# Two modulation matrices land outside the weight ring, and norm statistics are kept on four partition groups

## The edit

Sixteen tiles (modulation matrices 0 and 1) leave the ring. They are issued one after another at the start, into buffers that are not yet in use, each pair with a semaphore of its own; the ring begins with the tiles of the mixer's input product. TensorE multiplies matrix 0, spreads the first norm's result, turns row 0, multiplies matrix 1 and turns row 1.

For the norms, the products that sum the squares take 32 columns of the constant matrix, and 96 tokens go to each group of 32 partitions, so the statistics stand as 128 x 96 in place of 128 x 384. Root and reciprocal run on that, and four products, each with 32 rows of contraction, spread the result over all partitions of four banks, from where VectorE reads it. The gated MLP's four groups and the key norms of the four head pairs are put on four partition groups in the same manner, with 384 and 385 columns. The convolution's layer norm has the variance treated so, its last modulation step now stands ahead of the last mean, and the product behind it uses seven banks before one is used again, in place of four.

```diff
--- before.py
+++ after.py
...
-STREAM = [("mod0", DC), ("mod1", DC), ("in", IN_CH)] + [("mod%d" % _k, DC) for _k in range(2, 10)] + [
+HEAD_T = 2 * DC
+STREAM = [("in", IN_CH)] + [("mod%d" % _k, DC) for _k in range(2, 10)] + [
     ("out", 8), ("peer0", SEQ_TILES), ("pw1", 16), ("mod10", DC), ("mod11", DC), ("pw2", 8), ("peer1", SEQ_TILES)]
 POS, _at = {}, 0
 for _part, _n in STREAM:
...
 N_DENSE0 = POS["peer0"]
 N_DENSE = POS["peer1"] - SEQ_TILES
-T_Q0, T_PW1, T_Q1 = N_DENSE0, N_DENSE0 + 16, N_DENSE + 16
+T_Q0, T_PW1, T_Q1 = HEAD_T + N_DENSE0, HEAD_T + N_DENSE0 + 16, HEAD_T + N_DENSE + 16
 EARLY = 2
...
         gated = sb("gated", 2 * QW)
-        bank = [ctx.enter_context(nc.psum_tensor("bank%d" % i, [P, 512], F32)) for i in range(8)]
+        halves = [ctx.enter_context(nc.psum_tensor("banks%d" % i, [P, 4 * 512], F32)) for i in range(2)]
+        bank = [halves[i // 4][:, i % 4 * 512:i % 4 * 512 + 512] for i in range(8)]
+        spread_ln, spread = (a[:, :].rearrange("p (g t) -> p g t", g=4)[:, :, 0:TQ] for a in halves)
+        def quarters(a):
+            return a.rearrange("p (g t) -> p g t", g=4)
         def sm(name, a=0, b=None):
             buf, at = (small, SM) if name in SM else (smallm, MX)
...
         nil = sm("zeros").bitcast(BF16)
+        def head_tile(i):
+            if i < 4:
+                return smallm[:, i * D:(i + 1) * D]
+            if i < 7:
+                return h_sb[:, (i - 4) * D:(i - 3) * D]
+            if i == 7:
+                return ar(3072 + 2 * T, D)
+            return ar(ZP + A_CH * (TS + 2) + (i - 8) * D, D)
+        assert ZP + A_CH * (TS + 2) + DC * D <= IN_AT
         def mod_bank(k):
             return bank[2 + k if k < 2 else 7 if k < 10 else (5, 2)[k - 10]]
+        def pw2_bank(m):
+            return bank[(4, 5, 6, 0, 1, 2, 3, 4)[m]]
         def half_bank(p):
             return bank[4 + p if p < 3 else 0]
+        def spread_bank(g):
+            return bank[4 + g if g < 3 else 3]
         def norm_bufs(which):
...
             for c in (0, 4):
                 sp.dma_start(x3[:, c:c + 4], xd[:, c:c + 4]).then_inc(s_x, 16)
+            for i in range(HEAD_T):
+                sp.dma_start(head_tile(i), w_tiles[i]).then_inc(head_land[i // 2], 16)
             half = NMIXER // 2
             for n in range(N_DENSE0):
-                load(n, w_tiles[n])
+                load(n, w_tiles[HEAD_T + n])
                 if n == POS["in"] + 4:
                     sp.dma_start(smallm[:, 0:half], mixer_d[:, 0:half]).then_inc(s_mixer, 16)
...
             pool.memset(zp[:, :, TS + 1:TS + 2], 0.0).then_inc(pool_init, 1)
-            pool.memset(epsb[:, 0:1], EPS).then_inc(pool_init, 1)
-            pool.memset(epsb[:, 1:2], LN_EPS).then_inc(pool_init, 1)
+            pool.memset(epsb[:, 0:1], EPS * (32.0 / D) ** 2).then_inc(pool_init, 1)
+            pool.memset(epsb[:, 1:2], LN_EPS / 16).then_inc(pool_init, 1)
             pool.memset(epsb[:, 2:3], GN_EPS).then_inc(pool_init, 1)
+            pool.memset(epsb[:, 3:4], LN_EPS * (32.0 / D) ** 2).then_inc(pool_init, 1)
             def rests(l):
...
             def mod_evac(k):
-                act.wait_ge(dense_used, dense(POS["mod%d" % k] + 7))
-                if k >= 2:
+                if k < 2:
+                    act.wait_ge(head_rows, k + 1)
+                else:
+                    act.wait_ge(dense_used, dense(POS["mod%d" % k] + 7))
                     act.wait_ge(row_mm, k - 1)
...
                     act.activation(sq3[:, c, :], x3[:, c, :], ACT.Square).then_inc(sq_ready, 1)
                 act.wait_ge(ss_ready, u + 1)
-                act.activation(root, bank[0][:, 0:T], ACT.Sqrt, bias=epsb[:, 0:1]).then_inc(rt_ready, 1)
+                act.activation(root[:, 0:TQ], bank[0][:, 0:TQ], ACT.Sqrt, bias=epsb[:, 0:1], scale=(32.0 / D) ** 2)\
+                   .then_inc(rt_ready, 1)
                 if (l, which) == (0, 0):
                     mod_evac(0)
                     mod_evac(1)
                 if which < 2:
-                    act.wait_ge(mod_ready, 2 * l + which + 1)
                     if (l, which) == (0, 0):
                         for m in range(IN_SPLIT):
                             in_round(m)
+                    act.wait_ge(mod_ready, 2 * l + which + 1)
                     if which == 1 and l == 0:
                         act.wait_ge(s_out, 32)
                     if which == 1:
...
                 act.wait_ge(st_in, g + 1)
                 act.activation(gs[:, g, :], gc[:, g, :], ACT.Square).then_inc(act_ready, 1)
-            for g in range(4):
-                act.wait_ge(st_mm, 4 + g + 1)
-                act.activation(gs[:, g, :], half_bank(g)[:, 0:T], ACT.Sqrt, bias=epsb[:, 1:2]).then_inc(st_rt, 1)
+            act.wait_ge(st_mm, 8)
+            act.activation(gs[:, 0, :], bank[4][:, 0:T], ACT.Sqrt, bias=epsb[:, 1:2], scale=1.0 / 16).then_inc(st_rt, 1)
             for g in range(4):
                 act.wait_ge(gm_t, g + 1)
                 act.activation(gtok[:, g * T:(g + 1) * T], bank[g][:, 0:T], ACT.Copy).then_inc(gm_te, 1)
...
-            for p in range(4):
-                act.wait_ge(kk_ss, p + 1)
-                act.activation(tmp1[:, p, :], bank[p][:, 0:TS], ACT.Sqrt).then_inc(kk_rt, 1)
+            act.wait_ge(kk_ss, 4)
+            act.activation(tmp1[:, 0, :], bank[4][:, 0:TS], ACT.Sqrt).then_inc(kk_rt, 1)
             for d in range(2):
                 if d == 1:
                     act.wait_ge(rw_mm, RW_AT[(0, "Y", 3)] + 1)
                 else:
-                    act.wait_ge(lw_sum, 1)
+                    act.wait_ge(kk_spread, 4)
                 for p in range(4):
                     act.wait_ge(lw_mm, 8 * d + 2 * p + 1)
                     act.activation(tmp1[:, p, :], bank[p][:, 0:TS], ACT.Sigmoid,
...
             mod_evac(10)
+            mod_evac(11)
             for c in range(DC):
                 act.wait_ge(st_in, 6 + c)
                 act.activation(acq[:, c, :], accs[:, c, :], ACT.Square).then_inc(act_ready, 1)
             act.wait_ge(st_mm, 18)
-            act.activation(lroot, bank[5][:, 0:T], ACT.Sqrt, bias=epsb[:, 1:2]).then_inc(st_rt, 1)
-            mod_evac(11)
+            act.activation(lroot[:, 0:TQ], bank[5][:, 0:TQ], ACT.Sqrt, bias=epsb[:, 3:4], scale=(32.0 / D) ** 2)\
+               .then_inc(st_rt, 1)
             for c in range(DC):
                 act.wait_ge(st_in, 14 + c)
                 act.activation(h3[:, c, :], accs[:, c, :], ACT.Silu, scale=sm("lnc_g", c, c + 1),
...
                     act.wait_ge(res_done, DC + m - 1)
-                act.activation(pw2t[:, m % 2, :], bank[m % 4][:, 0:T], ACT.Identity,
+                act.activation(pw2t[:, m % 2, :], pw2_bank(m)[:, 0:T], ACT.Identity,
                                bias=sm("b_pw2", m, m + 1)).then_inc(pw2_ev, 1)
             norm_act(1, 1, res_done, lambda c: DC + c + 1)
             peer_act(1)
...
                     pe.wait_ge(sq_ready, DC * u + c + 1)
-                    mm = pe.matmul(bank[0][:, 0:T], sm("mean_d"), sq3[:, c, :], start=(c == 0), stop=(c == DC - 1))
+                    for g in range(4):
+                        mm = pe.matmul(bank[0][32 * g:32 * g + 32, 0:TQ], sm("mean_d", 0, 32),
+                                       sq3[:, c, TQ * g:TQ * g + TQ], start=(c == 0), stop=(c == DC - 1),
+                                       skip_group_check=True)
                 mm.then_inc(ss_ready, 1)
+            def norm_spread(which=0):
+                rstd = norm_bufs(which)[3]
+                u = norm_n[0]
+                pe.wait_ge(rs_ready, u)
+                for g in range(4):
+                    mm = pe.matmul(bank[4 + g][:, 0:TQ], sm("mean_d")[32 * g:32 * g + 32],
+                                   rstd[32 * g:32 * g + 32, 0:TQ], start=True, stop=True)
+                mm.then_inc(rs_spread, 1)
             def linear(n, out, rhs, ready=None, before=0):
...
+            def head_mod_rows(k):
+                pe.matmul(mod_bank(k)[:, :], nil[:, 0:P], nil.unsqueeze(1).to_broadcast([P, 2, 2 * P]),
+                          start=True, stop=True)
+                for c in range(DC):
+                    if c % 2 == 0:
+                        pe.wait_ge(head_land[(DC * k + c) // 2], 32)
+                    for hf in range(2):
+                        g = 32 * (hf + 2 * (c % 2))
+                        mm = pe.matmul(mod_bank(k)[g:g + 2, :], sil3[:, c, :],
+                                       head_tile(DC * k + c)[:, hf * 512:(hf + 1) * 512],
+                                       start=False, stop=True, skip_group_check=True)
+                mm.then_inc(head_rows, 1)
             def mod_turn(k):
                 pe.wait_ge(row_ready, k + 1)
                 if k >= 1:
...
             norm_pe()
-            mod_rows(0)
-            mod_rows(1)
+            head_mod_rows(0)
+            norm_spread()
             mod_turn(0)
+            head_mod_rows(1)
             mod_turn(1)
             for m in range(IN_CH):
```

(120 more changed lines are left out.)

## The computation

```python
def _rmsnorm(x, g):
    xf = x.astype(jnp.float32)
    y = xf * lax.rsqrt(jnp.mean(xf * xf, axis=-1, keepdims=True) + EPS)
    return (y * g.astype(jnp.float32)).astype(x.dtype)

def _layernorm(x, g, b, eps=LN_EPS):
    xf = x.astype(jnp.float32)
    m = jnp.mean(xf, axis=-1, keepdims=True)
    v = jnp.mean(jnp.square(xf - m), axis=-1, keepdims=True)
    return ((xf - m) * lax.rsqrt(v + eps) * g.astype(jnp.float32) + b.astype(jnp.float32)).astype(x.dtype)

def _modulation(cvec, w, b):
    return (jax.nn.silu(cvec) @ w + b)[:, None, :]

def _rwkv7_bidir(za, s0, i, p):
    ...
    kk = hs(k * p['k_k'][i])
    kk = kk / jnp.maximum(jnp.sqrt(jnp.sum(kk * kk, axis=-1, keepdims=True)), 1e-12)
    ...

def _chunk_gmlp(u, vb, i, p):
    n, T, _ = u.shape
    vb = _layernorm(vb.reshape(n, T, H_B, GD_B), ...)
    ...
    return u * sp.reshape(n, T, B_W)

def _conformer_conv(h, i, p, seg_len):
    ...
    z = _layernorm(zr.reshape(n, T, D), p['lnc_g'][i], p['lnc_b'][i])
    return jax.nn.silu(z) @ p['w_pw2'][i] + p['b_pw2'][i]

def _layer(x, mod, l, p, s0, seg_len):
    sh1, sc1, gt1, sh2, sc2, gt2 = jnp.split(mod.astype(x.dtype), 6, axis=-1)
    h = _rmsnorm(x, p['norm1'][l]) * (1 + sc1) + sh1
    s_fin = None
    if l % 2 == 0:
        y, s_fin = _mixer_ab(h, l // 2, p, s0)
    else:
        y = _conformer_conv(h, l // 2, p, seg_len)
    x = x + gt1 * y
    h = _rmsnorm(x, p['norm2'][l]) * (1 + sc2) + sh2
    x = x + gt2 * _peer(h, l, p)
    return x, s_fin
```

## Baseline

| | before |
|---|---|
| median of 3 runs | 3327.87 us |
| the profiled execution: time | 3333.64 us |
| the profiled execution: span | 3331.8 us |
| TensorE busy | 3171.1 us (95%) |
| VectorE busy | 2135.0 us (64%) |
| ScalarE busy | 1055.3 us (32%) |
| GpSimd busy | 350.1 us (11%) |
| expert products, L1230 and L1312, on the chain that ended last | 36% and 32% of the span |
| first norm's multiplications begin at | 53.74 us |
| VectorE reciprocals: 128x384, 128x1540 | 2.5 us, 9.8 us |
| reading from memory | 369.53 MB, 111 GB/s over the span |

### Profiler output for the unedited kernel

How to read it: one execution, slowest core, us unless ns; L and a number is a source line. 1 busy time by engine, 2 the same in 40 slices (tenths; PEclk the granted TensorE clock), 3 DMA queues, 4 the chain that set the end, 5 groups by cost and what they waited for, 6 DMA issues and landing times.

```text
span 3331.8 us, 64343 instructions
## 1 busy us (share of the span) xinstructions
PE 3171.1 (95%) x24070; PEld 2700.8 (81%) x24070; DVE 2135.0 (64%) x4255; ACT 1055.3 (32%) x1573; POOL 350.1 (11%) x162
## 2 busy tenths in 40 slices
PE   6979898999999999999999998999999999999998
PEld 3938684999998888888877545999988888887876
DVE  1654434696766767777853773895767776777843
ACT  2332121433233333332333223333233333332333
POOL 2500000554000000000000002562000000000000
PEclk7969799999999999999999998999999999999999
DMA  5451411334333333333333142343333333333331
GB/s 189 144 178 37 145 54 55 107 121 125 105 107 118 120 120 114 123 116 111 109 114 107 57 145 75 116 127 114 107 108 123 116 120 120 114 123 103 107 121 69
DMA packets 103840, 373.20 MB, mean 112 GB/s; under 512 B 12321, under 2 KB 14369, under 8 KB 103457
## 3 DMA queue, kind: packets, MB, share of 16 engines
q1 hardware_dynamic: 103712, 371.41, 35.6%
HBM read 369.53 MB, written 1.84 MB: 111 GB/s over the span
## 4 chain that ended last, share of the span: by engine, by line
PE 91%; DVE 4%; DMA 2%; ACT 1%; issue 1%; POOL 0%; SPq 0%; DVEq 0%; ACTq 0%
PE bank L1230 36%; PE bank L1312 32%; PE bank L942 4%; PE bank L1177 4%; PE bank L999 3%; PE bank L1289 2%; DMA ring<-in_w_tiles 2%; PE bank L1304 1%; PE bank L965 1%; PE bank L1367 1%; PE bank L933 1%; PE bank L981 1%; PE bank L1240 1%; DVE gated L1439 0%; PE bank L1207 0%
## 5 line engine op out<-in xcount | busy, mean ns | idle before, releaser
L1230 PE MATMUL bank<-h_parts,split 128*128 128x384 f32 x6912 | 1273.1, 340 | 21.9 <-POOL h_parts L598 19.8
L1230 PEld LDWEIGHTS bank<-h_parts,split 128*128 128x128 f32 x6912 | 1201.4, 189 | 29.4 <-issue 17.3
L1312 PE MATMUL bank<-split,coef_parts 128*128 128x512 f32 x4608 | 1103.3, 395 | 10.6 <-DVE coef_parts L1788 10.5
L644 ACT ACTIVATE split<-ring 128x1024 fp32r<-128x1024 f32 x544 | 576.1, 1060 | 1365.5 <-PE bank L1312 694.6
L1312 PEld LDWEIGHTS bank<-split,coef_parts 128*128 128x128 f32 x4608 | 853.8, 189 | 184.1 <-DVE coef_parts L1788 11.0
L1781 DVE TENSOR_TENSOR split<-ring,split 128x1024 fp32r<-128x1024 f32 x440 | 536.6, 1220 | 139.8 <-ACT split L644 139.5
L591 POOL TENSOR_TENSOR split<-ring,split 128x1024 fp32r<-128x1024 f32 x104 | 262.6, 2529 | 799.2 <-ACT split L644 799.2
L1788 DVE TENSOR_TENSOR coef_parts<-gated,coef_parts 128x384 fp32r<-128x384 f32 x256 | 141.9, 555 | 278.8 <-ACT coef_parts L829 278.8
L1758 DVE TENSOR_TENSOR hot_i<-iota_h,routes_t 128x1536 f16<-128x1536 f16 x256 | 243.7, 952 | 10.3 <-ACT gated L804 10.3
L1829 DVE SCALAR_TENSOR_TENSOR gated<-bank,gated 128x384 f32 (+1 forms) x128 | 71.4, 558 | 144.0 <-PE bank L1289 144.0
L1772 DVE TENSOR_TENSOR hot_g<-hot_j,gate_t 128x384 f16<-128x384 f16 x512 | 158.4, 351 | 0.3
(11 more groups left out here) (244 smaller groups left out, 2473.5 us busy)
## 6 DMA issues: line engine op xcount, KB each, us to landing
ring<-in_e_u SPq DMA_DIRECT2D x256, 512.0 KB, 3.6
ring<-in_e_v SPq DMA_DIRECT2D x256, 512.0 KB, 3.5
ring<-in_w_tiles SPq DMA_DIRECT2D x183, 512.0 KB, 3.7
x_sb<-in_x_t SPq DMA_DIRECT2D x2, 768.0 KB, 7.1
y_t<-gated SPq DMA_DIRECT2D x4, 384.0 KB, 2.5
smallm<-in_mixer SPq DMA_DIRECT2D x1, 1375.5 KB, 8.2
smallm<-in_mixer SPq DMA_DIRECT2D x1, 1375.0 KB, 6.5
small<-in_small SPq DMA_DIRECT2D x1, 738.0 KB, 4.6
```

The source lines that it names most:

```text
L644: act.activation(split[:, 2 * p_ * D:(2 * p_ + 1) * D], ring[:, r * D:(r + 1) * D], ACT.Copy)\
L1230: mm = pe.matmul(out, part(e, x, c * P, (c + 1) * P), hp4[:, y, c, :], start=(c == 0 and x == 0 and y == 0), stop=(c == DC - 1 and x == 1))
L1312: mm = pe.matmul(bank[2 * b + hf][:, :], cp4[:, sl, x, b * P:(b + 1) * P], part(e, y, hf * 512, (hf + 1) * 512), start=False, stop=True, s ...
```

## Expected

TensorE is busy 95% of the span, but the change touches the serial glue between its long stretches. Savings summed as 17 + 3 - 1 + 15 + 2 = 36 us, all on the chain setting the end: 3292 us, range 3281 to 3305.

## Measured

The kernel now needs 1.1% less time.

The changed kernel took 3290.95 us, the median of 4 runs (3283.84 to 3294.9), against 3327.95 us before (4 runs). The ratio is 0.9889, with a 95% interval of 0.9869 to 0.9909: 37 us less, of which the interval leaves 30 to 44.

What follows compares the result with a forecast made beforehand.

Steps and rivals of the forecast that it cites:

- The start: Kernel's start: sixteen modulation tiles issued together land near 29 us, normalisation begins near 37 us instead of 53.7, 17 us saved.
- The later norms: Four norms after the first: square sums save 2.5 us, reciprocal 1.9, root 0.3, spreading costs 0.9; 3.8 us each, 15 total.
- The key norms: Reciprocal falls from 9.8 to about 2.5 us, but products come behind it and ring slots free later; 3 us saved.
- The gated MLP: Three reciprocals go, but a later first group delays a ring release; 1 us lost.
- The convolution's layer norm: A modulation step now stands ahead of its last mean; 2 us gained.
- a way to a slower kernel: Small packed products cost as much per record as large, slower ring releases eat mixer gains; 3340 us, chance of slower 0.01.

## Review

### Why the prediction was right in its total, and wrong in two of its steps

The forecast was 3292 us (3281 to 3305) and the kernel took 3290.95 us. The main cause of the 37 us is twofold. Moving the sixteen head tiles (modulation matrices 0 and 1) out of the ring, with nothing else, saved 14 us (3316.17 us against 3330.63 us, ratio 0.996, 0.9946 to 0.9974); the packed statistics of the five RMS norms, with nothing else, saved 27 us (3303.59 us, ratio 0.9918, 0.9899 to 0.9937). Against them stands a loss of 8 us at the key norms. In what follows, the lead at a point is how much earlier the same work comes than in the kernel before, and the ring is the four slots through which the weight tiles stream.

The total agreed by luck: the key norms, booked as a gain of 3 us, lost 8, the convolution's layer norm gave nothing in place of 2, and terms that were too small and stretches at a higher clock made up for both.

- **The start: 17 us forecast.** The forecast, with the tiles issued together outside the ring, had them landed near 29 us, and the first multiplication near 37 us in place of 53.7. The trace has 30.7 and 35.9 us: right in mechanism, 17.8 us. In its size there is some luck: the tiles landed late by 1.7 us, and the last turn, forecast at 3.5 us, took 1.96 at a granted clock of 1.00. With the same start but the key norms as before, that turn took 3.59 us, and the first multiplication came at 37.5 us. Missing was that the multiplications behind it also go faster, so that the input product led by 20.8 us. The tiles alone give 17.2 us there. Of the rest, 3.65 us, 1.5 are the first multiplication, which comes earlier since the reciprocal is off the path, and 2.2 come from reading the inverse root in PSUM. With it copied to SBUF first, the multiplications that meet GpSimd took 1.37 us in place of 0.54, and the product began 2.8 us later, 0.6 of it the copy. The Trainium skill says in "SBUF — State Buffer", section "Who interferes with whom", that a VectorE instruction with two SBUF inputs contends with a GpSimd instruction that reads SBUF, and one with at most one such input does not; by that rule, this trace agrees.
- **The later norms: 3.8 us each forecast, 15 in all.** The mechanism held, the size was too small: 6.9, 5.0, 4.8 and 4.7 us, 21.4 in all. The forecast took 2.5 us off the square sums, which went from 6.08 to 2.54 us in themselves (3.5 us), and paid 0.9 us for the spreading, which took 0.48 us and a short wait. It also had no term for the faster multiplications: in the two norms ahead of the expert blocks, the way from the first multiplication to the block's first product went from 16.0 to 14.0 us, 2.0 us of the 6.9 and of the 4.8. About 1 us of the 5.0 is not the norm's: with the head tiles moved and all norms as before, that stretch was 1.0 us shorter too. Where 64 records stand for 16, each takes 0.04 us in place of 0.38. "TensorEngine Tiling (Array Packing)" in the Trainium skill, section "Theoretical Speedup", gives up to 4 times for a dimension of 32 or less; the trace has 2.4 times for the sums of the last norm, at a granted clock of 0.87 before and 0.58 after. What ends the wait for the root there is now its table: 1.28 us behind the last square.
- **The key norms: 3 us saved forecast. This step failed, and it is the costly one.** The forecast took 7.3 us off the reciprocal, saw that products would fall behind it and that the ring would be freed late, and allowed 4.3 us for both. The reciprocal did get 7.2 us shorter, but the stretch from the end of modulation matrix 3 to the scan's first product went from 45.1 to 53.3 us, 8.2 us lost, so the two together cost 15.4 us. With the key norms put back the stretch was 45.2 us. With the packed norms kept and only two modulation steps (two tiles multiplied in each) issued during the reciprocal, it was 45.1 us, at a granted clock of 0.58, close to the 0.56 of the long stretch and under the 0.69 of the kernel before. So most of the loss is the order of the ring's use: four slots must be emptied before they are refilled, and the two steps that empty them stood behind seven small products that took 9.3 us, and were followed by waits for transfers of 2.9 and 2.1 us. About 2 of the 8 us are small products at the lower clock, and it is open whether the order brought that about. The fault in the forecast was the size of its allowance: what the long reciprocal of the kernel before had covered was more than what was taken from it.
- **The gated MLP: 1 us lost forecast, 0.7 us measured.** The lead fell from 21.1 us (164.27 against 143.19, the first mean) to 20.4 us at the last transpose. Three reciprocals of 2.55 us went, and nothing was gained: the steps of modulation matrix 2 come later, and the last of them waits 2.0 us for its transfer (161.41 us), as forecast.
- **The convolution's layer norm: 2 us forecast, none measured. This step failed too.** The lead was 30.6 us ahead of it and 30.6 us behind it. The forecast left out the turn of the last modulation row. Before, its 2.60 us lay under the reciprocal; now the chain of the changed kernel reads

```profile
1970.16 0.76 PE banks L1483 x8
1970.91 3.50 PE banks L1048 x16
1974.41 43.15 PE banks L995 x128
```

  that is the spreading, then the turn (L1048, 3.50 us, at a granted clock of 0.50; at 1.00 the same turn took 1.96 us in the first norm), then the long product, which waits for TensorE and for nothing else.
- **What no step had:** 6.1 us of the profiled pair's distance are stretches at a higher granted clock (0.64 against 0.56, 1.00 against 0.80). That the two executions lie 40.4 us apart and the medians 37 comes from where each lies above its own median (5.7 and 2.2 us); whether these stretches are the cause is not shown.
- The forecast had named a way to a slower kernel, 3340 us: small records that cost as much as large ones, and late releases that eat the mixer's gain. Only its second half came true, and it cost 8 us and not 48.

Added up by the traces: 20.8 - 0.7 + 2.1 - 8.2 + 4.0 + 6.9 + 5.0 + 0.4 + 4.8 + 4.7 = 39.8 us, and 0.6 us between these points, which makes the 40.4 us of span.

### What to carry to other kernels

Before an operation on one engine is shortened, look at what another engine does under its cover, and ask which buffers that work releases: where a ring of few slots feeds the stretch, work that frees slots is worth placing in a gap; here two steps moved into one took 8 us off the stretch. A reduction that leaves the same number on all 128 partitions can be kept on four groups of 32, so that root and reciprocal run on a quarter of the columns; the spreading cost half a microsecond here, and it puts the result into PSUM, where VectorE can read it without meeting GpSimd. When a forecast total comes true, check its terms by the leads at fixed points of the program.

### What the runs showed of the hardware

- Whether VectorE's multiplication meets GpSimd depends on where its operands lie: 1.37 us with two operands in SBUF, 0.54 us with one of them in PSUM, in the midst of the same GpSimd work. The forecast had no term for that gain.
- The transfers of the head ended at 30.7 us, for 10.7 MB from 1.7 us on, about 370 GB/s; the forecast had taken 400.
- The load of ScalarE's table took 1.28 us, and the root began 0.02 us after it. The Trainium skill, "ScalarE: Activation LUTs", section "What ACT_TABLE_LOAD costs", has about 1283 ns for the load, which agrees, and a drain of about 1380 ns beside it; between the last square, the load and the root of this trace there is no such gap, and the measurement decides.
- VectorE's reciprocal took 2.55 us for 384 columns and 0.75 us for 96, where a multiplication of 384 columns took 0.55 us.
